# A decoder layer on eight cores: keys-by-x products ahead of attention's heads, own-span units between the heads

### Which function is being tuned?

```python
# per layer, D = 1024
h = rms_norm(x, g_mix)
qa, ka, va, ra, code, qb, kb, vb = split(h @ w_in)
log_a = log_sigmoid(code @ w_up + b) / 16
oa = gla_chunked(qa, ka, va, log_a)          # 4 heads, dk 64, dv 128
oa = rms_norm(oa, g_gla_out) * silu(ra)
ob = dilated_mixture(rope(qb), rope(kb), vb) # 8 heads of 64, three windows
x = x + concat(oa, ob) @ w_out
x = x + peer(rms_norm(x, g_peer))            # 8 heads x 16 experts of 16384, rows of u and v gathered
x = x + (p @ W) * sigmoid(rms_norm(x, g_ple) @ W_g)
out = rms_norm(x, g_final)
```

### What does the change do?

All kx units follow the values' units at once, with no head between. Then come the eight heads, with one of the six remaining units beside heads 0, 1, 2, 3 and 5, and the last one after head 7's transposes. The remainder of the last tile of x is made by VectorE instead of GpSimd, the splits of weight chunks on ScalarE and VectorE are placed anew, and the places of three peer-query chunks are changed.

```diff
--- before.py
+++ after.py
@@ -116,8 +116,8 @@
     places[C_R + 1] = t[0], t[1]
     places.update({C_OUT + i: at for i, at in enumerate(((t[2], t[3]), (t[4], t[5]), (("M", 0), ("M", 1)), (low[2], ("M", 2))))})
 
-    raw = (low[0], own_span, high[2], high[0], low[1], t[0], t[2], t[3])
-    rounded = (high[1], t[1])
+    raw = (low[0], own_span, high[2], high[0], low[1], t[0], t[1], t[2])
+    rounded = (high[1], t[3])
     places.update({C_WQ + h: (raw[h], rounded[h % 2]) for h in range(PH)})
     places[C_PLE] = t[4], high[2]
     gate = ((t[5], high[0]), (low[2], low[1]), (low[0], t[0]), (own_span, high[1]))
@@ -330,7 +330,7 @@
                  "codeT_done z_done z_log la_ready k_done k_raw "
                  "k_ready q_done q_copied q_rotated q_turned q_ready ktr_done far_ready sums_done "
                  "cum_ready dq_ready qexp kexp qd_ready kd_ready sufexp kend_ready unit_done unit_copied intra_done "
-                 "attn_zero attn_ready opened kx_done kx_hi kx_lo xb_hi xb_lo kend_hi kend_lo state_done state_ready scored topped exped "
+                 "attn_zero attn_ready opened kx_done kx_hi kx_lo xb_hi xb_lo xb_last kend_hi kend_lo state_done state_ready scored topped exped "
                  "pT_done pT_ready mixed mixed_read o_done o_summed o_ready cat_done catT_hi "
                  "catT_lo out_done projected x_scaled x_turned hT_hi hT_lo summed rstd").split()
         m = {n: sem(f"m_{n}") for n in names}
@@ -355,7 +355,8 @@
 
         plain = [sum(1 for n, _ in units[:u + 1] if n != "kx") for u in range(U)]
 
-        ATT = 8
+
+        BESIDE = dict(zip((0, 1, 2, 3, 5, AH), range(KX + KD, U)))
 
         X_ORDER = (*PREFIX[KT_TILES - 2:], *PREFIX[:KT_TILES - 2])
         CAT = (slice(4, 8), slice(0, 4))
@@ -477,7 +478,7 @@
             pool.wait_ge(m["q_ready"], 1)
             pool.wait_ge(m["q_ready"], 2)
             G.memset(a_place[:], 0.0).then_inc(m["attn_zero"], 1)
-            for i, t in enumerate(X_ORDER):
+            for i, t in enumerate(X_ORDER[:-1]):
                 pool.wait_ge(m["xb_hi"], i + 1)
                 G.tensor_tensor(x_before[t][1], x_before_raw[t], x_before[t][0].bitcast(F32), ALU.subtract)\
                     .then_inc(m["xb_lo"], 1)
@@ -612,14 +613,7 @@
                 w = (CAT[g].stop - CAT[g].start) * P
                 A(catT[0][:, CAT[g], :].rearrange("p k t -> p (k t)"), ps[:, 7, 0:w], ACT.Copy).then_inc(m["catT_hi"], 1)
 
-            for u in range(U):
-                if ATT <= u < ATT + 2 * AH and (u - ATT) % 2 == 0:
-                    expo((u - ATT) // 2)
-                if u == ATT + 2 * AH:
-                    square_heads()
-                    cat_hi(0)
-                if u == ATT + 2 * AH + 1:
-                    W.hi(act, C_OUT + 3)
+            for u in range(KX + KD):
                 if units[u][0] == "kx":
                     kx_part(u - KX)
                 else:
@@ -632,23 +626,31 @@
                     W.hi(act, C_GV)
                 if u == 7:
                     W.hi(act, C_GV + 1)
-                if 8 <= u < KX:
+                if 8 <= u < KX - 1:
                     x_before_hi(X_ORDER[u - 6])
+                if u == KX - 2:
+                    x_before_hi(X_ORDER[-1])
                 if u == KX + 2:
                     W.hi(act, C_R)
-                if u == KX + KD:
+            for h in range(AH):
+                expo(h)
+                if h in BESIDE:
+                    copy_unit(BESIDE[h])
+                if h == 1:
                     W.hi(act, C_R + 1)
-                if u == KX + KD + 1:
+                if h == 2:
                     W.hi(act, C_OUT)
-                if u == KX + KD + 2:
+                if h == 4:
                     W.hi(act, C_OUT + 1)
-                if u == KX + KD + 3:
-
-                    A(o_t[:, 0:1], gT[:, 0:1], ACT.Silu)
-                    W.hi(act, C_OUT + 2)
-
+
+            A(o_t[:, 0:1], gT[:, 0:1], ACT.Silu)
+            square_heads()
+            copy_unit(BESIDE[AH])
             act.wait_ge(m["unit_copied"], plain[-1])
             A(opened, opened, ACT.Silu).then_inc(m["opened"], 1)
+            cat_hi(0)
+            W.hi(act, C_OUT + 2)
+            W.hi(act, C_OUT + 3)
             W.hi(act, C_WQ)
             cat_hi(1)
             W.hi(act, C_WQ + 1)
@@ -856,36 +858,35 @@
                 TT(catT[1][:, CAT[g], :].rearrange("p k t -> p (k t)"), ps[:, 7, 0:w],
                    catT[0][:, CAT[g], :].rearrange("p k t -> p (k t)").bitcast(F32), ALU.subtract).then_inc(m["catT_lo"], 1)
 
-            for u in range(ATT, U):
-                h = (u - ATT) // 2
-                if h < AH:
-                    if (u - ATT) % 2 == 0:
-                        maximum(h)
-                        if h:
-                            output(h - 1)
-                    else:
-                        copy_pT(h)
-                if units[u][0] == "kx":
-                    kx_part(u - KX)
-                if u == ATT + 1:
-                    W.lo(dve, C_GV + 1)
-                if u == KX + 3:
+            W.lo(dve, C_GV + 1)
+            last_x = X_ORDER[-1]
+            dve.wait_ge(m["xb_hi"], len(PREFIX))
+            TT(x_before[last_x][1], x_before_raw[last_x], x_before[last_x][0].bitcast(F32), ALU.subtract)\
+                .then_inc(m["xb_last"], 1)
+            for k in range(KD):
+                kx_part(k)
+                if k == 4:
                     W.lo(dve, C_R)
-                if u == KX + KD + 1:
+            for h in range(AH):
+                maximum(h)
+                if h:
+                    output(h - 1)
+                if h == 1:
                     copy_state()
-                if u == KX + KD + 2:
+                if h == 2:
                     W.lo(dve, C_R + 1)
-                if u == KX + KD + 3:
+                if h == 3:
                     W.lo(dve, C_OUT)
-                if u == ATT + 2 * AH:
-                    output(AH - 1)
+                if h == 5:
                     W.lo(dve, C_OUT + 1)
-            W.lo(dve, C_OUT + 2)
-            cat_lo(0)
+                copy_pT(h)
             heads_roots()
+            output(AH - 1)
             dve.wait_ge(m["opened"], 1)
             steps(TT(opened, opened, g_gla, ALU.mult))
             open_heads()
+            cat_lo(0)
+            W.lo(dve, C_OUT + 2)
             W.lo(dve, C_OUT + 3)
             cat_lo(1)
             W.lo(dve, C_WQ)
@@ -1111,7 +1112,9 @@
                 if k == 0:
                     pe.wait_ge(m["kend_lo"], len(PREFIX))
                 for i, t in enumerate(X_ORDER):
-                    if k == 0:
+                    if k == 0 and i == len(PREFIX) - 1:
+                        pe.wait_ge(m["xb_last"], 1)
+                    elif k == 0:
                         pe.wait_ge(m["xb_lo"], i + 1)
                     for b, d in PASSES:
                         last = mm(out, x_before[t][b][:, k, :], (kend_hi, kend_lo)[d][t],
@@ -1161,21 +1164,9 @@
                     last = nc.tensor.transpose(ps[:, 7, i * P:(i + 1) * P], cat[:, k * P:(k + 1) * P], ident[:])
                 last.then_inc(m["cat_done"], 1)
 
-            sums_in_span()
-            for u, (n, t) in enumerate(units):
-                h = (u - ATT) // 2
-                if u >= ATT and (u - ATT) % 2 == 0:
-                    if h < AH:
-                        score(h)
-                    if 0 < h <= AH:
-                        mix(h - 1)
-                elif u >= ATT and h < AH:
-                    turn(h)
-                if u == ATT + 2 * AH:
-                    outputs(0)
-                    outputs(1)
-                    turn_cat(0)
-
+            def unit(u):
+
+                n, t = units[u]
                 if u == 0:
                     pe.wait_ge(m["q_copied"], 2)
                 elif u == 1:
@@ -1190,13 +1181,32 @@
                     if units[u - 1][0] != n:
                         W.wait_lo(pe, n)
                     natural(n, t, ps[:, u % 2, 0:CW]).then_inc(m["unit_done"], 1)
-                if units[u - 1][0] == "kx":
+
+            sums_in_span()
+            for u in range(KX + KD):
+                unit(u)
+                if u > KX:
                     states(u - 1 - KX)
                 if u == 1:
                     sums_before_span()
                 if u in (KT_TILES - 2, KT_TILES - 1):
                     for h in range(2):
                         intra(2 * (u - KT_TILES + 2) + h)
+            for h in range(AH):
+                score(h)
+                if h:
+                    mix(h - 1)
+                if h in BESIDE:
+                    unit(BESIDE[h])
+                if h == 0:
+                    states(KD - 1)
+                if h == AH - 1:
+                    outputs(0)
+                    outputs(1)
+                turn(h)
+            unit(BESIDE[AH])
+            mix(AH - 1)
+            turn_cat(0)
 
             def project(c, first, end):
 
```

### What did one profiled run look like?

One profiled execution on the slowest core, in us unless ns is written; L12 is line 12 of the kernel. 1 busy time (PEld: TensorE's weight loads), 2 busy tenths in 40 slices (PEclk: granted clock), 3 DMA queues, 4 the chain that ended last, 5 costly groups with the idle time before them and its releaser, 6 DMA issues.

```text
span 693.7 us, 7077 instructions; the slowest of 8 cores (689.6 to 693.7 us)
## 1 busy us (share of the span) xinstructions
PE 533.4 (77%) x2420; PEld 352.9 (51%) x2420; DVE 416.7 (60%) x879; ACT 297.1 (43%) x633; POOL 220.1 (32%) x169
## 2 busy tenths in 40 slices
PE   3898989999999952766775874875966858865865
PEld 3897889988899941332331431431422423421335
DVE  3957358643437672845855846737738657754563
ACT  5730554343236443254353534443543543544432
POOL 2997031132000012332433433333533434344300
PEclk9999999799999985999999899998999998899998
DMA  8940343141049899999999999999999999999940
GB/s 233 296 119 27 111 164 99 61 122 61 1 137 343 278 297 339 342 317 347 334 332 344 338 327 345 335 340 342 329 341 341 338 334 336 340 342 336 342 155 30
DMA packets 33206, 178.62 MB, mean 257 GB/s; under 512 B 3713, under 2 KB 10258, under 8 KB 13074
## 3 DMA queue, kind: packets, MB, share of 16 engines
q0 software_dynamic: 18432, 134.23, 56.8%
q1 hardware_dynamic: 14738, 43.94, 20.0%
HBM read 177.24 MB, written 0.52 MB: 256 GB/s over the span
## 4 chain that ended last, share of the span: by engine, by line
PE 44%; DMA 32%; DVE 14%; ACT 6%; issue 3%; POOL 1%; SPq 0%; DVEq 0%; POOLq 0%; ACTq 0%
DMA x_rows<-in_experts,x_expert 30%; PE ps L1591 11%; PE ps L923 9%; DVE x_rows L1487 5%; PE ps L932 4%; PE ps L947 3%; PE ps L1117 2%; PE ps L1641 2%; PE ps L1105 2%; PE ps L1213 2%; DMA big_raw<-in_xT 1%; DVE big L190 1%; PE ps L1083 1%; PE ps L1071 1%; DVE w_L L190 1%
## 5 line engine op out<-in xcount | busy, mean ns | idle before, releaser
L1591 PE MATMUL ps<-x_rows,x_diag 128*128 128x512 f32 x508 | 264.6, 652 | 113.4 <-ACT x_diag L1362 113.4
L1487 DVE CUSTOM_DVE_ANT_0 x_rows<-x_rows,xg 128x1024 f32<-128x1024 f32 x128 | 155.9, 1224 | 139.5 <-DMA x_rows<-in_experts,x_expert 139.1
L1321 POOL DMA_INDIRECT x_rows<-in_experts,x_expert x128 | 148.6, 1161 | 261.5 <-PE ps L1591 246.8
L1591 PEld LDWEIGHTS ps<-x_rows,x_diag 128*128 128x128 f32 x508 | 94.9, 204 | 237.5 <-ACT x_diag L1362 161.2
L1353 ACT ACTIVATE x_acts<-x_dots,s_norm 128x1 f32<-128x1 f32 x128 | 38.0, 297 | 218.5 <-DVE x_dots L1487 217.5
L923 PE MATMUL ps<-w_H,big 128*128 128x256 f32 x320 | 64.7, 297 | 0.0
L923 PEld LDWEIGHTS ps<-w_H,big 128*128 128x128 f32 x320 | 53.9, 203 | 0.7 <-issue 0.6
L1362 ACT ACTIVATE x_diag<-s_ident,x_weight 128x128 f32<-128x128 f32 x127 | 51.2, 403 | 4.1
L923 PE MATMUL ps<-w_L,big 128*128 128x256 f32 x160 | 47.0, 294 | 0.0
L1356 ACT ACTIVATE x_weight<-x_gate,x_acts 128x1 f32<-128x1 f32 x128 | 38.0, 297 | 4.2
L947 PE MATMUL ps<-w_H,big 128*128 128x272 f32 x128 | 28.6, 320 | 13.3 <-DVE w_L L674 11.1
(11 more groups left out here) (289 smaller groups left out, 850.1 us busy)
## 6 DMA issues: line engine op xcount, KB each, us to landing
w_L_raw<-in_w_chunks SPq DMA_DIRECT2D x15, 1024.0 KB, 8.0
big_raw<-in_w_chunks SPq DMA_DIRECT2D x9, 1024.0 KB, 11.4
big_raw<-in_xT SPq DMA_DIRECT2D x8, 512.0 KB, 12.5
big_raw<-in_x_before SPq DMA_DIRECT2D x6, 512.0 KB, 4.2
w_H_raw<-in_w_chunks SPq DMA_DIRECT2D x2, 1024.0 KB, 13.0
x_rows<-in_experts,x_expert POOLq DMA_INDIRECT x128, 13.4
m_k_raw<-in_w_chunks SPq DMA_DIRECT2D x1, 1024.0 KB, 10.5
big_raw<-in_keysT SPq DMA_DIRECT2D x1, 1024.0 KB, 9.0
```

Of the source, the lines that this page charges most:

```text
L1321: nc.gpsimd.indirect_dma_start(rows[i % RING][:], None, a["experts"], bass.IndirectOffsetOnAxis(ap=expert[:, i:i + 1], axis=0))\
L1487: V.tensor_tensor_reduce(out=u, in0=u, in1=xg[:], scale=1.0, scalar=0.0, op0=ALU.mult, op1=ALU.add, accum_out=dots[:, i:i + 1]).then_inc(m ...
L1591: last = mm(ps[:, 4 + half, :], diag[i % DIAG][:], rows[i % RING][:, D + half * BANK:D + (half + 1) * BANK], start=(i == 0), stop=(i == LA ...
```

### How fast was the old version?

| | |
|---|---|
| time, median of 3 | 695.36 us (695.2 to 695.65) |
| span of the profiled execution, slowest core | 693.7 us (cores 689.6 to 693.7) |
| TensorE busy | 533.4 us (77%) |
| VectorE, ScalarE, GpSimd busy | 416.7, 297.1, 220.1 us |
| DMA share, 170 to 190 us | 0.00 |
| DMA share, 200 to 260 us | 0.86 to 1.00 |
| last two units before the output projection | from 222.53 us, 5.76 us of TensorE |
| output projection begins | 228.94 us |
| first gather issued | 257.14 us |

### What did the forecast say?

It took TensorE to bound the changed stretch and gathers the expert stage; 8 us less load work against a 4 us later start gave -4 us, partly discounted to 692.2 us, range 688.5 to 697.

### Faster or slower?

New time over old: 1.0108, so slower.

The changed kernel takes 702.04 us (median; 701.78 to 704.86) beside 695.5 us for the kernel before, a ratio of 1.0108 with a 95% interval of 1.0082 to 1.0133. It is slower by 6.5 us.

What follows compares the result with a forecast made beforehand.

Steps and rivals of the forecast that it cites:

- Both terms of its sum: Before the expert stage: gathers start about 4 us later; beside the gathers: 8 us less load work; sum -4 us.
- 2 us in the heads: Heads 4 and 6, score to transposes: about 2.5 us of steps covered only by the 1.48 us mix, 1 us each.
- 2 us behind the last unit: End of mixing stage: sums of squares, roots, opening, transposes and concatenation split, formerly hidden under units, stand bare, about 2 us.
- The loads' gain: Keys products end about 21 us earlier, so later weight loads fill idle DMA time; 8 us saved beside the first gathers.
- The waits: Heads 4 and 6 plus the end of the mixing stage: together the gathers start about 4 us later.
- The other side: Expert stage held by its first heads' latency chain, no gain from free DMA, 4 us paid in full: 699 us; slower 0.23.

### Why was the prediction wrong?

The forecast was 692.2 us, a gain of 3; it was a loss of 6.5. Both terms of its sum came out near their measured size. What failed is the step that priced TensorE's new waits by their length alone, 2 us in the heads and 2 us behind the last unit, and so put what the clock does behind them at nothing: it cost 9.3 us on the slowest core.

**The main cause: TensorE's clock fell behind waits of 0.8 us.** The change leaves heads 4 and 6 without a unit between their scores and their transposes, and TensorE waits 0.8 us in each for the exponential. On four of eight cores the granted clock then fell from 1.00 to 0.50, from 2.4 to 1.2 GHz; at the wait of 1.7 us that ends the mixing stage it fell on two more, and on those four a second time. From head 6's transposes to the start of the output projection, core 0 took 23.4 us (217.61 to 241.03) and core 1, which kept its clock, 15.7 us (214.63 to 230.32); from there to the first gather, 29.8 and 28.2 us. That is 7.7 + 1.6 = 9.3 us for a term that the sum did not have, and the slowest core sets the time. Dividing the same matmuls so that no head is bare took the kernel from 702.0 to 694.5 us, with a clock of 1.00 on all cores in the heads. Filling each of the two waits with 8 useless matmuls gave 698.1 us, again without a fall in the heads; the same 8 ahead of the scores, with the waits left in, 706.2 us, with falls on three cores. The Trainium skill, "TensorE: Matmul & The Clock Gate", section "Part 1: The HAM clock gate", knows two levels of the clock in its measurements, a full and a half rate. The changed kernel's trace agrees from 200 to 250 us, with 1.00 and 0.50 and values between them only in windows in which it changed. The Trainium skill, in the section "A second HAM failure mode: psum-queue depth-cycling" of the same page, tells of a kernel whose clock went up and down because TensorE idled for very short times, and often, between groups of matmuls. The trace agrees as to short waits, 0.8 us; here they were only two, 11 us apart.

**The loads' gain was right, a little high.** The forecast said that ending the keys products some 21 us earlier would let the weight loads fill idle DMA time and save 8 us of traffic beside the gathers. Measured, the load traffic beside the first gathers went from 3.48 MB (in 18 us) to 1.07 MB (in 20 us), and the way from the first gather to the end from 435.3-438.6 to 426.7-431.3 us, 6.6 us less on average. Putting 2.1 MB of loads back beside the gathers cost 6.3 us.

**The waits were right as waits.** The forecast had 1 us each in heads 4 and 6 and 2 us behind the last unit; measured 0.8 and 0.8, and 1.7 + 0.5. On the two cores whose clock did not fall, the way from the transposes of the queries to the first gather took 162.4 us; before, 158.1 on six of eight cores: 4.3 us, where the forecast had 4. On the slowest core it took 171.8 us.

**The other side was named for the wrong reason.** The forecast's way to slower, 699 us, was an expert stage that gains nothing from free DMA time. It did gain. The slower time came from ahead of it.

**The sum again, with the missing term:** -6.6 (loads, average of the cores) + 4.3 (waits) + 9.3 (clock, on the slowest core) = +7.0 us, against 6.5 measured.

What stays open: why the clock falls on some cores and not on others with the same waits. The runs show that with the two waits filled no core fell in the heads, and that with them left in only some cores did; the length of a wait alone does not decide, as a last wait shortened to pieces of at most 1.0 us was followed by no fall on any core. How long the clock stayed low depended on the head: 17 us behind head 6, up to the next whole unit, and 10 us behind head 4. With halved units and the residual's products in the last wait, the way to the first gather took 160.3 us on six of eight cores, 2.2 more than before, and the way behind it 6.1 less on average; that sum says 691 us, and the kernel took 694.05. In its profile the cores ended 3.1 us earlier than before on average, but the slowest only 1.7 (693.7 to 692.0), and the slowest sets the time; the rest was not traced.

### What carries over to other kernels?

When work is moved off a stretch that TensorE fills without a gap, ask of each wait that appears not only how long it is but what the clock does behind it: here 4.3 us of waits came with 9.3 us of lower clock on the slowest core. Spread independent matmuls so that each chain through VectorE and ScalarE has some beside it; half a unit in each of four heads gave 694.5 us where whole units in two of them gave 702.0. On many cores, compare the fastest with the slowest in the changed kernel first: the same program with and without the fall stood side by side in one profile.

### What was not expected of the hardware?

- Waits of 0.8 us, on an engine that was otherwise busy (9.17 us of 10), were followed by a clock of 0.50, in head 4 on some cores, in head 6 on others, and in the heads of the other four cores not at all.
- Useless work made the kernel faster: 8 matmuls of 128x256 at each of two places, 1.0 us for the 8, took 702.0 to 698.1 us; 24 at each were still not slower than none (701.03 us).
- The same 8 matmuls ahead of the scores instead of behind them and the mix, made it 706.2 us.
